# Sigmoid and Silu of a hybrid mixer's front end written as Exp, add and reciprocal

### What does this kernel compute?

```python
# D_MODEL = 2048, SEQ = 2048, CHUNK = 64
proj = h @ w_in
(qa, fa, ia, ga, qb, kb, vb, gb, gk_low, ma, mb) = jnp.split(proj, _in_split_points(), axis=-1)
f = lower_bound + (1.0 - lower_bound) * jax.nn.sigmoid(fa.astype(jnp.float32))
o_a = chunked_gated_linear_recurrence(
    to_heads(jax.nn.silu(qa), A_HEADS), to_heads(1.0 - f, A_HEADS),
    to_heads(ia, A_HEADS), to_heads(jnp.log(f), A_HEADS))
y_a = gated_head_rmsnorm(o_a.astype(jnp.float32), ga, a_norm_w)   # rmsnorm per head, times silu(ga)
gk = jax.nn.log_sigmoid((gk_low @ w_gk2 + b_gk2).astype(jnp.float32)) / GATE_LOGIT_NORMALIZER
o_b = chunked_gated_linear_recurrence(
    to_heads(qb, B_HEADS) * (B_KEY_DIM ** -0.5), to_heads(kb, B_HEADS),
    to_heads(vb, B_HEADS), to_heads(gk, B_HEADS))
y_b = gated_head_rmsnorm(o_b.astype(jnp.float32), gb, b_norm_w)   # times silu(gb)
merged = jax.nn.sigmoid(ma) * (y_a @ w_up_a) + jax.nn.sigmoid(mb) * (y_b @ w_up_b)
return merged @ w_o
```

### What was edited?

In the fronts of both kinds of head, each Sigmoid or Silu becomes Exp of the negated argument on ScalarE, then on VectorE an add of 1 and a reciprocal, and for Silu a product with the projection, read from PSUM. It concerns the f, q and g projections of an A head and the two g projections of a B head. The Sigmoid and Silu of the merge and of the feed-forward part stay.

```diff
--- before.py
+++ after.py
@@ -561,10 +561,28 @@
                 stage_N(1)
                 yield
 
+            def silu_gate(dst, p):
+                for hf in range(2):
+                    act(H(F4, hf), H(p, hf), AF.Exp, scale=-1.0)
+                for hf in range(2):
+                    tr.op('dve', lambda e, t_=H(F4, hf): e.tensor_scalar_add(out=t_.ap, in0=t_.ap, scalar1=1.0),
+                          reads=[H(F4, hf)], writes=[H(F4, hf)])
+                for hf in range(2):
+                    tr.op('dve', lambda e, t_=H(F4, hf): e.reciprocal(out=t_.ap, in_=t_.ap),
+                          reads=[H(F4, hf)], writes=[H(F4, hf)])
+                for hf in range(2):
+                    tt(H(dst, hf), H(p, hf), H(F4, hf), ALU.mult)
+
             def frontA_gen(h, S):
                 p = dense(w_in_d[8 + h], hT)
                 for hf in range(2):
-                    act(H(F0, hf), H(p, hf), AF.Sigmoid)
+                    act(H(F0, hf), H(p, hf), AF.Exp, scale=-1.0)
+                for hf in range(2):
+                    tr.op('dve', lambda e, t_=H(F0, hf): e.tensor_scalar_add(out=t_.ap, in0=t_.ap, scalar1=1.0),
+                          reads=[H(F0, hf)], writes=[H(F0, hf)])
+                for hf in range(2):
+                    tr.op('dve', lambda e, t_=H(F0, hf): e.reciprocal(out=t_.ap, in_=t_.ap),
+                          reads=[H(F0, hf)], writes=[H(F0, hf)])
                 for hf in range(2):
                     ts(H(F0, hf), H(F0, hf), omlb.cols(h, h + 1), lb.cols(h, h + 1), ALU.mult, ALU.add)
                 for hf in range(2):
@@ -582,9 +600,17 @@
                 yield
                 p = dense(w_in_d[0 + h], hT)
                 for hf in range(2):
-                    act(H(F5, hf), H(p, hf), AF.Silu)
-                for hf in range(2):
-                    tt(H(S.B2, hf), H(F5, hf), H(F3, hf), ALU.mult)
+                    act(H(F5, hf), H(p, hf), AF.Exp, scale=-1.0)
+                for hf in range(2):
+                    tr.op('dve', lambda e, t_=H(F5, hf): e.tensor_scalar_add(out=t_.ap, in0=t_.ap, scalar1=1.0),
+                          reads=[H(F5, hf)], writes=[H(F5, hf)])
+                for hf in range(2):
+                    tr.op('dve', lambda e, t_=H(F5, hf): e.reciprocal(out=t_.ap, in_=t_.ap),
+                          reads=[H(F5, hf)], writes=[H(F5, hf)])
+                for hf in range(2):
+                    tt(H(F5, hf), H(F3, hf), H(F5, hf), ALU.mult)
+                for hf in range(2):
+                    tt(H(S.B2, hf), H(p, hf), H(F5, hf), ALU.mult)
                 yield
                 p = dense(w_in_d[16 + h], hT)
                 for hf in range(2):
@@ -592,8 +618,7 @@
                 yield
                 tail_transposes(S, 1)
                 p = dense(w_in_d[24 + h], hT)
-                for hf in range(2):
-                    act(H(S.B4[0], hf), H(p, hf), AF.Silu)
+                silu_gate(S.B4[0], p)
                 yield
 
             def gk_low():
@@ -642,13 +667,11 @@
                     act(H(S.B3[1], hf), H(p, hf), AF.Copy)
                 yield
                 p = dense(w_in_d[48 + 2 * h], hT)
-                for hf in range(2):
-                    act(H(S.B4[0], hf), H(p, hf), AF.Silu)
+                silu_gate(S.B4[0], p)
                 yield
                 tail_transposes(S, 2)
                 p = dense(w_in_d[49 + 2 * h], hT)
-                for hf in range(2):
-                    act(H(S.B4[1], hf), H(p, hf), AF.Silu)
+                silu_gate(S.B4[1], p)
                 yield
 
             def step(g):
```

### What does the profiler show before the change?

How to read it: one execution, slowest core, us unless ns; L and a number is a source line. 1 busy time by engine, 2 the same in 40 slices (tenths; PEclk the granted TensorE clock), 3 DMA queues, 4 the chain that set the end, 5 groups by cost and what they waited for, 6 DMA issues and landing times.

```text
span 4550.2 us, 47321 instructions; the slowest of 8 cores (4534.6 to 4550.2 us)
## 1 busy us (share of the span) xinstructions
PE 3942.9 (87%) x18784; PEld 1747.1 (38%) x18784; DVE 984.7 (22%) x1290; ACT 983.7 (22%) x1255; POOL 356.6 (8%) x679
## 2 busy tenths in 40 slices
PE   5477887799987999999966778778999799999996
PEld 1133333344333444444422334333444344444442
DVE  0243322211112111111133343322111211111103
ACT  0455533211103000000016564331000300000001
POOL 1000000011100000000000000000110000000000
PEclk9999988899998999999987989898999899999998
DMA  9532222599972454545464232223447245454543
GB/s 160 117 51 47 44 49 40 80 149 148 150 144 47 68 85 66 88 66 84 67 130 106 45 51 47 42 40 56 77 79 153 47 66 87 64 85 67 86 66 102
DMA packets 123930, 368.97 MB, mean 81 GB/s; under 512 B 24856, under 2 KB 25240, under 8 KB 123712
## 3 DMA queue, kind: packets, MB, share of 16 engines
q0 software_dynamic: 97200, 314.85, 43.2%
q1 hardware_dynamic: 26512, 51.09, 3.8%
HBM read 663.86 MB, written 16.83 MB: 150 GB/s over the span
## 4 chain that ended last, share of the span: by engine, by line
PE 76%; ACT 8%; DVE 6%; issue 4%; DMA 4%; SPq 1%; DVEq 0%; ACTq 0%; POOL 0%; POOLq 0%
PE PD L309 72%; ACT R L267 6%; DVE R L282 3%; DVE R L270 2%; DMA WR<-w_ada_l 2%; PE PA L368 2%; DMA R<-xT 1%; ACT L267 1%; SPq L288 1%; ACT R L439 1%; PE PT L436 1%; DVE R L456 1%; PE PD L615 0%; PE PD L323 0%; PE PO L528 0%
## 5 line engine op out<-in xcount | busy, mean ns | idle before, releaser
L309 PE MATMUL PD<-R,WR 128*128 128x512 bf16 x16128 | 3598.4, 385 | 131.2 <-ACT R L267 98.0
L309 PEld LDWEIGHTS PD<-R,WR 128*128 128x128 bf16 x16128 | 1587.5, 99 | 2108.7 <-issue 293.5
L267 ACT ACTIVATE R<-PD 128x1024 f32<-128x1024 f32 (+2 forms) x350 | 270.9, 788 | 2302.1 <-PE PD L309 2300.0
L270 DVE TENSOR_TENSOR R<-PD,R 128x1024 bf16<-128x1024 f32 (+2 forms) x168 | 197.3, 1174 | 1751.6 <-PE PD L309 1741.7
L267 ACT ACTIVATE R<-R 128x512 f32<-128x512 f32 (+3 forms) x398 | 303.7, 801 | 794.4 <-DVE R L282 353.7
L282 DVE SCALAR_TENSOR_TENSOR R<-PD,CS,R 128x1024 f32<-128x1024 f32 x160 | 205.4, 1284 | 633.6 <-PE PD L309 630.3
L270 DVE TENSOR_TENSOR R<-R 128x1024 f32<-128x1024 f32 (+3 forms) x224 | 199.2, 918 | 593.2 <-ACT R L267 587.9
L288 POOL DMA_DIRECT2D WR<-w_in_l x176 | 92.9, 528 | 1404.9 <-PE PD L309 691.9
L288 POOL DMA_DIRECT2D WR<-w_fi_l x176 | 92.9, 528 | 1120.8 <-PE PD L309 1081.1
L267 ACT ACT_TABLE_LOAD x117 | 150.1, 1283 | 137.7 <-PE PD L309 117.1
L368 PE MATMUL PA<-WR,CS 128*1 128x512 bf16 x384 | 125.2, 459 | 54.9 <-DMA WR<-w_ada_l 38.0
(11 more groups left out here) (44 smaller groups left out, 741.2 us busy)
## 6 DMA issues: line engine op xcount, KB each, us to landing
WR<-w_in_l POOLq DMA_DIRECT2D x176, 512.0 KB, 5.3
WR<-w_fi_l POOLq DMA_DIRECT2D x176, 512.0 KB, 5.2
WR<-w_ada_l POOLq DMA_DIRECT2D x96, 512.0 KB, 9.0
WR<-w_fo_l POOLq DMA_DIRECT2D x128, 352.0 KB, 4.3
R<-xT SPq DMA_DIRECT2D x64, 512.0 KB, 14.5
WR<-w_o_l POOLq DMA_DIRECT2D x32, 512.0 KB, 9.1
outT<-R SPq DMA_DIRECT2D x32, 512.0 KB, 5.0
WR<-w_upa_l POOLq DMA_DIRECT2D x32, 256.0 KB, 4.7
```

The source lines that it names most:

```text
L267: tr.op('act', lambda e: e.activation(out=out.ap, in_=in_.ap, func=func, **kw), reads=rd, writes=[out])
L270: tr.op(eng, lambda e: e.tensor_tensor(out=out.ap, in0=in0.ap, in1=in1.ap, op=op), reads=[in0, in1], writes=[out])
L309: fns = [(lambda e, kc=kc: e.matmul(p.ap[0:ncols, c0:c1], w.ap[:, kc * ncols:(kc + 1) * ncols], acts[kc].ap[:, c0:c1], start=(kc == 0), st ...
```

### What were the times without the change?

| | before |
|---|---|
| runs, us | 4549.63 and 5126.19 |
| profiled execution's own time, us | 4551.24 |
| its span on the slowest core, us | 4550.2 |
| PE (TensorE) busy | 3942.9 us, 87% |
| DVE (VectorE) busy | 984.7 us, 22% |
| ACT (ScalarE) busy | 983.7 us, 22% |
| ACT_TABLE_LOAD | 117 of them, 150.1 us, 1283 ns each |
| granted TensorE clock, mean of a core | 0.928 to 0.947 of full |

### What happened to the run time?

New time over old: 1.0739, so slower.

The changed kernel is slower: 1.0739 times the kernel before (95% interval 1.0721 to 1.0757). The profiled execution spans 4881.1 us on its first core against 4550.2 us. The time before is 4550 us to within a few us; the changed kernel took 4878.55 to 4892.95 us in the three runs that are compared, and runs of either kernel in which one die or both showed a lower clock and a longer time are left out.

A forecast was written before the change was run, and what follows sets the result against it. It took the mixer heads as bound by a chain of waits between ScalarE and VectorE; 4550 us plus 325 us for 16 A heads and 64 us for 8 B heads gave 4939, forecast as 4935 us, between 4830 and 5050.

The forecast's parts named there:

- What bounds the stage: Mixer heads: TensorE, busy 79 of 100 us in A heads, waits for a chain passing between ScalarE and VectorE.
- The reciprocal's price: VectorE in A heads: six reciprocals a head, each assumed at three scans, 3.6 us, together 21.6 us a head.
- An estimate by eight plain passes: VectorE's reciprocal as eight passes of 0.52 us: 4.2 us a half, sum about 5010 us; not the figure used.
- The table loads: ScalarE in A heads: loads between Sigmoid or Silu and Ln/Exp go, a credit of 3.7 us a head.
- The adds and products: VectorE in A heads: adds for three gates, 3.1 us, and multiplies for two, 2.7 us: 5.8 us a head.
- What hides behind matmuls: A heads: about 3.4 us of the added 23.7 us a head is hidden, leaving 20.3 us, 325 us for 16.
- The B heads: Two gates hold PSUM buffers longer; only the last delays the next head's matmuls, 8 us a head, 64 us for 8.
- The other side: Strongest contrary case: a reciprocal costs a plain pass, 0.52 us; about 4580 us, no change; chance within 2% 0.07.

### Why was the prediction right?

The forecast was 4935 us, slower, between 4830 and 5050 us; the kernel is 7.39% slower (interval 7.21 to 7.57%), near 4887 us.

**The main cause.** A reciprocal on VectorE takes 3.31 us for 128x512 float32 elements. Each A head runs six of them and each B head four, in VectorE's in-order queue; all six, and the last two of a B head, stand ahead of work of the recurrence on which TensorE waits. With each reciprocal replaced by a plain pass of 0.41 us, and all else of the change kept, the kernel took 4561 us, 1.0025 of the kernel before: the reciprocals' length is the loss.

**What bounds the stage: right.** The prediction took the A heads as bound by the chain between ScalarE and VectorE, although VectorE was busy only 22% of the whole span. TensorE has three waits in an A head, one behind each gate: for the states of either half and for the norm. In the A heads of one supertile they grew from 53 to 130 us in all, and the stage from 371.1 to 504.7 us. TensorE's busy time in the stage grew too, by 45 us; the last paragraph of this section takes that up.

**The reciprocal's price: 3.6 us assumed, 3.31 us measured.** The profile before has no reciprocal, and the assumption, three times the slowest VectorE pass, was a guess that came near. It makes 6 x 0.3 x 16, about 28 us too much, in the A heads. An estimate by eight plain passes, which rested on the Trainium skill (VectorE: DVE Perf Modes, "First, the fixed hardware budget": an iterative divide with a repeat count of 8), was 4.2 us and about 5010 us in all; the trace disagrees with that estimate: 3.31 us is 6.4 times the 0.52 us pass that it multiplied. It is eight times the 0.41 us pass of the experiment, so the factor depends on which pass is called plain, and a single buffer size doesn't settle it.

**The table loads: the term that was most mis-sized.** The prediction credited 3.7 us an A head, the share that the chain of waits named. With the loads alone taken out of the kernel before, the kernel took 4442 us, 113 us less, and an A head 6.4 to 6.8 us less. That is some 45 us of credit missed. A part of it is the clock: in the eight A heads TensorE's idle time fell from 69 to 30 us, and its busy time too, from 278 to 266 us, at a granted clock of 0.96 against 0.93. Why the chain's share was too small beyond that isn't shown. The Trainium skill (ScalarE: Activation LUTs, "What ACT_TABLE_LOAD costs") gives 1.28 us for the load and 1.38 us of drain, 2.66 us a switch. The trace agrees with the first number. It doesn't show the second: an activation that ends at 424.09 us is followed by a load at 424.12 and the next activation at 425.41, 1.29 us after the load's start, and six loads were worth 6.4 to 6.8 us.

**The rest of the A head's sum.** The adds and products were put at 5.8 us and measure 5.1 (six adds of about 0.44 and four products of about 0.62). What hides behind matmuls was put at 3.4 us, a figure for which the prediction gives no source. From the kernel without loads to the changed one an A head grew by 23.1 us (320.2 to 504.7 us for eight), where six reciprocals and 5.1 us make 25.0. The 1.9 us between them are what hides, less what the slower matmuls add. So 19.9 + 5.1 - 6.4 - 1.9 gives the measured 16.7 us, where 20.3 was forecast; it closes because the last term is the remainder. Over 16 heads the price of the reciprocal (28 us), the adds and products (11) and the credit (45) lean to the slow side and the hidden part (24) to the fast side: about 60 us, which is why the forecast is 48 us high.

**The B heads: right in the sum, by luck in the way.** The forecast was 8 us a head, 64 us; measured are 8.4 us, 67 us. The prediction had the gates hold the PSUM buffers of their projections, so that the last gate delays the next head's matmuls. That it is the last gate alone was right. But TensorE waited for no such buffer in the B heads traced: what grew, from 2.99 to 11.57 us, is its wait for the state updates that stand behind the last gate in VectorE's queue. Two reciprocals and an add price both ways alike, so the number held. The prediction also called a B head 36 us long; the period is 71.5 us, for the stretch of 146 us that it read held two heads and not four. The term came from the gate and not from the length, so the sum was not harmed.

**The other side.** A reciprocal at the price of a plain pass would have given 4580 us, no change. The run with a plain pass of 0.41 us gave 4561 us, so no change is what such a price gives, though two errors cancel in that forecast: measured, an A head is then 0.9 us faster than before, and a B head, which it left as it was, 3.4 us slower. Its premise, the price, was wrong. So the change is two nearly equal effects, 113 us won from the loads (4555 to 4442 us) and 119 us lost again to adds, products and plain passes (4442 to 4561 us), with what the reciprocals take beyond a plain pass, some 325 us (4561 to about 4887 us), on top.

**Left out.** TensorE's clock had no term. On the core that was profiled as the slowest, the granted clock in the A heads of the first supertile fell from 0.93 to 0.77, their dense matmuls took 275.0 us against 240.4, and TensorE was busy for 323 us against 278. The other cores of the same execution bound what this costs: cores 2 to 7 ran there at 0.80 to 0.81, were busy for 308 to 313 us, and took 500.3 to 502.0 us for the eight A heads; cores 0 and 1, at 0.77 and busy for 322 to 323 us, took 504.7 and 505.6 us. So 10 to 15 us of slower matmuls lengthened the stage by 3 to 5 us, about a third. By that, an estimate of the clock's share in the 133.6 us is 15 us (a third of 45); the rest of it is hidden behind other engines' work.

### What carries over to other kernels?

Before you replace a table function by Exp and a reciprocal, price the reciprocal: here one (3.31 us) cost more than two and a half table loads (1.28 us each), and it took two a gate. Removing table loads alone was worth 2.5%, so the aim was sound; the means to it has to be cheaper than the loads. Where an engine is in order and feeds a recurrence, what counts is what stands in its queue ahead of the recurrence, however idle the engine is on average; moving work back in the queue gave about 50 us of the 106 that were forecast, and brought a wait for the buffer that the moved work holds. And when cores of one execution run at different clocks, compare the same core of two kernels, or cores at like clocks.

### What did the runs show of the hardware?

- RECIPROCAL of 128x512 float32 in SBUF takes 3.31 us in all three places (3312, 3321 and 3320 ns), eight times a TENSOR_SCALAR with two operations on the same buffers (411 to 419 ns).
- Exp, Ln, Copy, Square and Identity alternate without a table load: 117 loads became 11, and none is left in the A heads of the first supertile.
- The same projection of 32 matmuls takes from 7.07 us, in the kernel before, to 10.41 us, in the kernel after on core 0:

```profile
434.63 10.41 PE L309 MATMUL PD<-R,WR 128*128 128x512 bf16 x32
```

  In the stretch from 420 to 480 us around it the granted clock is 0.71, a mix of the two levels, 1.2 and 2.4 GHz; in the A heads before it was 0.93. Core 4 of the same execution took 8.57 us for this projection, after a longer wait (7.53 us against 5.92), at 0.80. So the stage with more waiting has the lower clock, but the wait just before a projection doesn't set its length.
- The chain of waits puts a long instruction of an in-order queue down to "issue" (49.1% of the chain after the change). The timeline beside it tells that most of these pieces are the reciprocals.
